# Block-by-block waits for streamed weights, and another order on ScalarE and VectorE, in an 8-core decoder trunk

**Trace summary.** How to read it: one execution, slowest core, us unless ns; L and a number is a source line. 1 busy time by engine, 2 the same in 40 slices (tenths; PEclk the granted TensorE clock), 3 DMA queues, 4 the chain that set the end, 5 groups by cost and what they waited for, 6 DMA issues and landing times.

```text
span 2156.0 us, 30636 instructions; the slowest of 8 cores (2142.4 to 2156.0 us)
## 1 busy us (share of the span) xinstructions
PE 2062.1 (96%) x10810; PEld 1034.0 (48%) x10810; DVE 1092.2 (51%) x1738; ACT 836.0 (39%) x1338; POOL 81.8 (4%) x154
## 2 busy tenths in 40 slices
PE   5999989999899899999999999999999999999996
PEld 2565756665544444444444444444434344444442
DVE  3548475313773857531384465741167375753137
ACT  3463054212655306421274522631166450642125
POOL 0000000000000000000000000000000000000000
PEclk9999999999999999999999999999999999999998
DMA  8334434534343353454576334444343344335332
GB/s 189 61 60 99 88 59 70 98 59 83 66 79 59 88 98 59 72 96 75 109 171 164 59 79 75 87 83 78 59 79 70 59 97 78 60 69 98 69 58 79
DMA packets 36663, 180.00 MB, mean 83 GB/s; under 512 B 3362, under 2 KB 6562, under 8 KB 18594
## 3 DMA queue, kind: packets, MB, share of 16 engines
q0 software_dynamic: 22624, 147.87, 38.1%
q1 hardware_dynamic: 13348, 29.09, 4.1%
q10 hardware_dynamic: 544, 1.08, 0.2%
HBM read 309.11 MB, written 12.58 MB: 149 GB/s over the span
## 4 chain that ended last, share of the span: by engine, by line
PE 86%; DMA 4%; DVE 4%; issue 3%; ACT 2%; DVEq 0%; ACTq 0%; SPq 0%; POOLq 0%
PE PS L358 66%; PE PS L375 10%; PE PS L442 6%; DMA WB<-wst 2%; PE PS L395 1%; PE PS L444 1%; PE PS L482 1%; DMA XB<-xT 1%; DMA U2B<-bvrow 1%; DMA XA<-xT 1%; DVE S L1086 1%; PE PS L453 0%; DVE XA L1256 0%; ACT U1A L669 0%; PE PS L401 0%
## 5 line engine op out<-in xcount | busy, mean ns | idle before, releaser
L358 PE MATMUL PS<-U0A,WB 128*128 128x512 bf16 (+2 forms) x2304 | 402.2, 333 | 0.8 <-ACT U4B L712 0.6
L358 PE MATMUL PS<-U0B,WB 128*128 128x512 bf16 x1792 | 395.6, 379 | 5.1 <-ACT U56B L740 5.1
L358 PEld LDWEIGHTS PS<-U0A,WB 128*128 128x128 bf16 x2304 | 223.5, 98 | 164.6 <-issue 2.9
L358 PEld LDWEIGHTS PS<-U0B,WB 128*128 128x128 bf16 x1792 | 173.6, 98 | 209.1 <-issue 6.6
L786 ACT ACTIVATE TMP<-PS 128x512 f32<-128x512 f32 (+1 forms) x256 | 151.0, 599 | 247.9 <-PE PS L358 222.7
L669 ACT ACTIVATE U1A<-PS 128x512 f32<-128x512 f32 (+1 forms) x64 | 37.2, 600 | 423.4 <-PE PS L375 216.8
L1506 POOL DMA_DIRECT2D WB<-wst x138 | 73.9, 536 | 1934.3 <-PE PS L358 1284.8
L358 PE MATMUL PS<-U3A,WB 128*128 128x512 bf16 (+1 forms) x640 | 118.2, 338 | 0.0
L358 PE MATMUL PS<-U3B,WB 128*128 128x512 bf16 x512 | 117.7, 379 | 0.0
L1223 DVE TENSOR_TENSOR U1A<-U1A 128x512 bf16<-128x512 f32 (+3 forms) x64 | 44.1, 690 | 98.4 <-ACT U1A L669 98.4
L358 PE MATMUL PS<-U2A,WB 128*128 128x512 bf16 (+1 forms) x480 | 93.3, 343 | 0.0
(11 more groups left out here) (206 smaller groups left out, 2770.3 us busy)
## 6 DMA issues: line engine op xcount, KB each, us to landing
WB<-wst POOLq DMA_DIRECT2D x132, 1024.0 KB, 9.3
wfold<-WB SPq DMA_DIRECT2D x4, 1024.0 KB, 4.2
outT<-XA SPq DMA_DIRECT2D x16, 256.0 KB, 3.5
outT<-XB SPq DMA_DIRECT2D x16, 256.0 KB, 6.1
WB<-wfold POOLq DMA_DIRECT2D x4, 1024.0 KB, 6.3
WB<-wst POOLq DMA_DIRECT2D x6, 512.0 KB, 6.0
XB<-xT SPq DMA_DIRECT2D x4, 512.0 KB, 13.0
U2A<-wsT SPq DMA_DIRECT2D x4, 512.0 KB, 6.0
```

The source lines that it names most:

```text
L358: m = e.matmul(PS[:, bk, 0:w], WB[:, b, k * kstride + fi * 128: k * kstride + (fi + 1) * 128], rhs(k, c0, c0 + w), start=(k == 0), stop=(k ...
```

**Old kernel.**

| what | value |
|---|---|
| time, median of 3 (lowest to highest) | 2158.5 us (2156.14 to 2161.95) |
| profiled execution: own time / span of the slowest core | 2157.85 us / 2156.0 us |
| spans of the 8 cores | 2142.4 to 2156.0 us |
| TensorE (PE) busy | 2062.1 us, 96% |
| VectorE (DVE) / ScalarE (ACT) / GpSimd (POOL) busy | 1092.2 / 836.0 / 81.8 us |
| mean granted TensorE clock of the cores | 0.989 to 0.991 |
| chain of waits that ended last | PE 86%, DMA 4%, DVE 4%, issue 3%, ACT 2% |

**Task.**

```python
h = rmsnorm(x, pre_mix_g[i])
proj = h @ w_in[i] + b_in[i]                       # 1024 -> 5120: z, u, v, two gates
z = proj[..., :1024]
uv = jax.nn.gelu(proj[..., 1024:3072])
gates = jax.nn.sigmoid(proj[..., 3072:]).reshape(B, S, 2, D)
u, v = uv[..., :1024], uv[..., 1024:]
ya = pool_mixer(z, pool_w[i], pool_scale[i]) @ w_pa[i]
yb = sgu_mixer(u, v, sgu_ln_g[i], sgu_ln_b[i], sgu_w_s[i], sgu_b_s[i]) @ w_pb[i]
merged = gates[:, :, 0] * ya + gates[:, :, 1] * yb
x = x + rmsnorm(merged @ w_o[i], post_mix_g[i])
h = rmsnorm(x, pre_ffn_g[i])
f = jnp.square(jax.nn.relu(h @ w_ff1[i])) @ w_ff2[i]
x = x + rmsnorm(f, post_ffn_g[i])
gate = jax.nn.sigmoid(x @ w_ple_gate[i])
e = p[i] @ w_ple_proj[i]
x = x + rmsnorm(gate * e, post_ple_g[i])
```

**Change tried.** Three things. On TensorE, `ple`, `fold` and `v_stage` ask for each weight block where its first product is issued, not for all at their start. On ScalarE and VectorE the lists are put in another order: in the first pass the normalised heads of stream B go ahead of the set-up of the v bias; the z evacuations of B, the pooling of B's last group and A's SGU gates around the fold, the squares and ReLUs at the start of the MLP, and the gates, squares and copies of the embedding change places. `vn` takes several chunks. The work itself, the tiles and the loads are the same.

```diff
-            def v_stage(s, p, b0, b1):
+            def v_stage(s, p):
...
-                    for half, b in enumerate((b0, b1)):
+                    for half in range(2):
+                        b = block(p, V0 + half)
...
-            def fold(p, bp, bs):
-
+            def fold(p):
+
+                bp = block(p, POOLW)
                 q.wait_ge(*dFold(p, 7))
                 for half in range(2):
+                    bw = block(p, PA0 + half)
...
-                                             WB[:, bs[half], (g * 2 + dc) * 512:(g * 2 + dc + 1) * 512],
+                                             WB[:, bw, (g * 2 + dc) * 512:(g * 2 + dc + 1) * 512],
...
-            def ple(s, p, b, between):
+            def ple(s, p, between):
                 g = SPAN[p][s]
 
                 def proj(oc):
+                    b = block(p, PROJ)
                     q.wait_ge(*s_p[s](p, 0))
...
-                side("G", mG, s, p, 0, b[0], xb, ready, ends, g.cbs, between)
+                side("G", mG, s, p, 0, block(p, GATE0), xb, ready, ends, g.cbs, between)
                 for oc in range(4):
                     proj(oc)
-                rows("G", mG, s, p, 4, b[2], xb, ready, ends, g.cbs, after=proj)
+                rows("G", mG, s, p, 4, block(p, GATE1), xb, ready, ends, g.cbs, after=proj)
...
-                bs = [block(p, GATE0), block(p, PROJ), block(p, GATE1)]
-                ple(A, p, bs, lambda: sums(B, p, FFO))
-                ple(B, p, bs, lambda: sums(A, p, PLE))
+                ple(A, p, lambda: sums(B, p, FFO))
+                ple(B, p, lambda: sums(A, p, PLE))
...
ScalarE, heads of the later passes
-                    rs_ln(B, p, PRE)
-                    z(A, p, 2)
-                    rs_exp(B, p, PRE)
-                    z(A, p, 3)
+                    rsqrt(B, p, PRE)
+                    z(A, p, 2, 3)
...
ScalarE, first pass
-                vn(A, p, 0)
-                ga(B, p, 0, 1)
-                vn(A, p, 1)
-                ga(B, p, 2, 3)
+                    ga(B, p, 0, 1, 2, 3)
+                    vn(A, p, 0, 1)
+                else:
+                    vn(A, p, 0)
+                    ga(B, p, 0, 1)
+                    vn(A, p, 1)
+                    ga(B, p, 2, 3)
...
ScalarE, gates
-                z(B, p, 4)
+                z(B, p, 4, 5, 6)
                 ga(B, p, 4, 5)
-                z(B, p, 5)
+                z(B, p, 7)
                 ga(B, p, 6, 7)
-                gb(B, p, 0)
-                z(B, p, 6, 7)
-                gb(B, p, 1, 2, 3)
+                gb(B, p, 0, 1, 2, 3)
...
ScalarE, start of the MLP
-                squares(A, p, EPSN, 5, 6, 7)
                 relu(A, p, 0, 1, 2)
+                squares(A, p, EPSN, 5)
+                relu(A, p, 3)
+                squares(A, p, EPSN, 6, 7)
                 h_copy(B, p, 0)
-                relu(A, p, 3, 4, 5)
+                relu(A, p, 4, 5)
...
ScalarE, embedding
-                gate(A, p, 0, 1)
-                squares(A, p, PLE, 0, 1)
-                x_copy(B, p, 0, 1, 2)
-                gate(A, p, 2, 3)
+                gate(A, p, 0, 1, 2)
+                squares(A, p, PLE, 0)
+                x_copy(B, p, 0)
+                gate(A, p, 3)
+                squares(A, p, PLE, 1)
+                x_copy(B, p, 1, 2)
+                gate(A, p, 4)
                 x_copy(B, p, 3)
-                gate(A, p, 4)
...
VectorE, heads of the first pass
+                    h_norm(B, 0, *range(8))
                     bias_setup()
-                    h_norm(B, 0, *range(8))
...
VectorE, around the fold
                 sgu_gate(A, p, 4, 5)
-                pool(B, p, 7)
                 sgu_gate(A, p, 6, 7)
                 if p < L:
                     for n in range(8):
                         fold_copy(p, n)
                 sgu_gate(B, p, 4, 5)
                 sgu_gate(B, p, 6, 7)
+                pool(B, p, 7)
...
VectorE, start of the MLP
                 mul(B, p, MIX, 0)
+                relu_sq(A, p, 0, 1)
+                add(B, p, MIX, 0)
+                relu_sq(A, p, 2)
                 sq_add(A, p, EPSN, 5)
-                add(B, p, MIX, 0)
+                relu_sq(A, p, 3)
+                mul(B, p, MIX, 2)
                 sq_add(A, p, EPSN, 6)
-                relu_sq(A, p, 0, 1, 2, 3)
-                mul(B, p, MIX, 2)
```

More of the change, by code:

```diff
@@ L481, in proj @@
                         for bk, (c0, w) in zip(bks, g.cbs):
-                            m = e.matmul(PS[:, bk, 0:w], WB[:, b[1], kc * 1024 + oc * 128: kc * 1024 + (oc + 1) * 128],
+                            m = e.matmul(PS[:, bk, 0:w], WB[:, b, kc * 1024 + oc * 128: kc * 1024 + (oc + 1) * 128],
                                          PB[s][:, kc, c0 - g.r[0]:c0 - g.r[0] + w], start=(kc == 0), stop=(kc == 1))
@@ L541, in tensor_program @@
                 for s in (A, B):
-                    v_stage(s, p, block(p, V0), block(p, V1))
+                    v_stage(s, p)
                     in_rows("GA", mGA, aGA, s, GA0, 0)
@@ L551, in tensor_program @@
                 if p < L:
-                    fold(p, block(p, POOLW), [block(p, PA0), block(p, PA1)])
+                    fold(p)
                 in_rows("GB", mGB, aGB, B, GB1, 4, after=lambda i: sgu_head(B, p, i))
@@ L757, in v_norm, with vn @@
                 e.activation(out=RSTD[:], in_=RSTD[:], func=AF.Exp, scale=-0.5).then_inc(aVr.hit(p, 1), 1)
-            def vn(s, p, c):
+            def vn(s, p, *every):
                 q.wait_ge(*dNmr(p, 0))
-                e.activation(out=S[s].vn(c), in_=S[s].vt(c), func=AF.Identity, scale=RSTD[:, s, c + 1:c + 2],
-                             bias=NMR[:, s, c + 1:c + 2]).then_inc(aN[s].hit(p, c - SPAN[p][s].c0), 1)
+                for c in every:
+                    e.activation(out=S[s].vn(c), in_=S[s].vt(c), func=AF.Identity, scale=RSTD[:, s, c + 1:c + 2],
+                                 bias=NMR[:, s, c + 1:c + 2]).then_inc(aN[s].hit(p, c - SPAN[p][s].c0), 1)
             def h_copy(s, p, *every):
```

**Forecast.** TensorE, busy 96% of the span, was taken to set the end, so only its gaps could be filled. Savings of 19.2 + 6 + 5 + 5.1 + 3.0 = 38.3 us gave 2120 us, range 2106 to 2138.

**After the run.** The edit saved 2.4% of the run time.

The changed kernel takes 2107.85 us (median; 2105.71 to 2109.17) against 2158.96 us (2156.14 to 2161.95): 51.1 us less, a ratio of 0.9762 with a 95% interval of 0.9745 to 0.9779.

The account below looks back on a forecast made before the run.

Parts of the forecast that it names:

- The main cause: TensorE at the embedding: asking for the third block where it is used saves 15.6 + 3.6 = 19.2 us.
- the sums of stream B: After the embedding: they and dependent VectorE and ScalarE work come earlier by nearly as much; little returns as new wait.
- The low clock: Slow TensorE products behind the embedding's wait: about 1.2 us in each of three passes, 3.6 us.
- The gates ahead of squares and copies: Embedding: frees the banks for which TensorE waits 7.8 us; 6 us counted.
- The heads of stream B ahead of the bias: First pass: B's heads no longer stand behind the bias set-up, a wait of 6.1 us; 5 us counted.
- The allowance for the GELUs that still need the bias: First pass: of the heads' 6.1 us only 5 counted, since stream B's GELUs still need that bias.
- The z evacuations and the fold: TensorE's waits for z evacuations give 5.1 us, and the fold, with its late pooling, 3.0 us.
- The way to the other side: TensorE without pauses gets a lower clock, stretching its 2062 us by 64, less 38: about 2185 us; chance slower 0.03.
- The 0.96: Mean granted TensorE clock assumed for the slower outcome, instead of 0.99.

**Why the forecast held, and what it left out.**

The forecast was 2120 us (2106 to 2138) from a sum of 38.3 us; the kernel took 2107.85 us, 51.1 less than before: inside the range, close to its lower end. The causes were the ones forecast; the sum was 13 us short.

**The main cause.** TensorE waited, ahead of each of the four embeddings, for the last of three weight blocks, whose load starts only when the second-last output block of the MLP has been read; the first product needs another block. With these waits alone put back into the changed kernel it took 2127.0 us, 19.1 more, and the median core's span (the median of the eight cores' spans, over all executions that count for the ratio) was 17.8 us longer. Moved alone in the old kernel they gave a ratio of 0.9899 (0.9874 to 0.9923), 21.8 us, and 18.0 by the median core's span. The forecast said 19.2: 15.6 of idle time and 3.6 of low clock after it. That the sum agrees so closely is in part luck, for its two terms were off in opposite ways: with the waits back, idle time grew by 12.7 us and the rest of TensorE's span, by slower products, by 6.5 (means of the eight cores). The 15.6 were read on the slowest core, whose four waits were the longest; on the seven others they came to 12.5 to 14.0 us. The forecast also said that the sums of stream B would come earlier too, so that little would come back as a new wait. That held: with the waits moved alone the wait for the gates was 7.8 us, as before, and in the changed kernel the sums themselves wait 1.7 us longer (13.8 against 13.0 us and 4.6 against 3.7).

**The low clock was the term that was too small.** The forecast's sum of 38.3 holds 34.7 us of idle time and 3.6 of low clock, the latter behind three of the embedding's waits only. Measured on the mean of the eight cores, idle time fell by 33.4 us and the rest of TensorE's span by 12.5. (The idle time agrees by offset: the embedding's was put too high, and two waits of the fold and the start of the MLP were left out.) Slow products stood behind other gaps as well: 32 products took 9.81 us after the wait for the heads, where 31 of them took 6.85 in the change; 16 took 3.63 instead of 1.96 after the longest wait for the gates, and 8 took 1.92 instead of 1.06 at the embedding of the first pass, which the forecast left without this term (timeline of TensorE on the slowest core, before and then after):

```profile
537.32 1.92 PE L375 MATMUL PS<-U2A,WB 128*128 128x264 bf16 x8 [4.15 <-DMA WB<-wst]
```

```profile
520.73 1.06 PE L375 MATMUL PS<-U2A,WB 128*128 128x264 bf16 x8
```

**The gates ahead of squares and copies**, forecast 6 us: with ScalarE's old order there the kernel took 2113.03 us, 5.2 more; the median core's span was 5.8 longer, and stream B's products in the last embedding (median of the cores, one execution of each kernel) began 7.3 us later. The size was right.

**The heads of stream B ahead of the bias**, forecast 5 us: with the old order put back the last embedding began 4.0 us later by the same mark, the median core's span was 4.0 longer and the time was 2110.11 us. The allowance for the GELUs that still need the bias was right in kind: they hold TensorE for 1.86 us.

**The z evacuations and the fold**, forecast 5.1 + 3.0 = 8.1 us, were put a little too low. With all of it put back the kernel took 2116.6 and 2117.23 us in two runs, 9.1 more; the median core's span was 10.3 longer and the last embedding began 11.0 us later. The forecast counted only the fold's wait for the SGU bank behind the pooling, 3.0 us. Two more waits of the fold stood in the same view of the kernel before (waits of TensorE), and went with it:

```profile
PE PS L469 <- DMA WB<-wst: 2.6, 2, 1.5
...
PE PS L469 <- DVE WB L1175: 1.6, 2, 1.0
```

The first is the wait for the weight blocks, the other that for the fold's own copies; 0.5 us of the latter is left after the change.

**Left out of the sum:** the order of squares and ReLUs in the first pass. With the old order back the last embedding began 1.8 us later, and the median core's span was 1.4 longer; the gap there is 3.60 us against 1.44.

**The way to the other side**, a lower clock for a busier TensorE, did not come: the cores' mean granted clock rose from 0.989 to 0.991 before to 0.996 and 0.997, as the low stretches here follow idle time. The 0.96 that it was priced with was an assumption that no run shows.

**What stays open.** The five parts, put back one at a time, make 43.1 of the 44.9 us by which the last embedding began earlier, but that rests on one execution of each kernel. By the median core over all executions that count they make 39.3 of 45.6 us, and by the time 36.0 of 51.1. Whether the rest comes from the parts together or from what was not tried alone (the block waits of the v projection, which were 0.3 us in all on the slowest core before, a reciprocal root ahead of two z evacuations, the normalised v chunks) was not tested. The time fell by more than the median core's span because it is that of the slowest core: that one stood 4.6 to 12.3 us above the median core before and 2.7 to 5.7 after. In the profiled execution before, the distance from the first core to the last grew from 6.4 us at the first v products to 13.8 at the last embedding, against 3.9 and 6.3 after; the slowest core had the longest waits at the embedding, 15.6 us in all. Why they were longest there was not tested.

**To carry to other kernels.**

Wait for each streamed block at the product that reads it: a wait for a group of blocks costs the latest of them, even when the first product needs another. Where one engine sets the end, read each of its gaps with the speed of the instructions behind it, and free its banks before doing the side work of the stage. When parts of a change are smaller than the interval of the time, compare a fixed mark late in the traces, over all cores, and the span of the median core over several executions: a mark from one execution had the five parts add up better than they do.

**What the runs showed of the hardware.**

A gap mostly costs more than its length. In the changed kernel with the embedding waits back, 4.75 us of idle time were followed by eight products in 3.50 us instead of 1.89, with a granted clock of 0.51 over two microseconds: that is the lower of TensorE's levels, 1.2 of 2.4 GHz. The Trainium skill, page "TensorE: Matmul & The Clock Gate", section "HAM oscillation — how this bites in real kernels", tells of a kernel whose waits for transfers bring the clock down again and again, so that the products behind each wait run slow; this trace agrees, by the 3.50 us beside the 1.89.

It is not so behind every gap, and the length of the gap alone does not tell. Before the change and with the waits back, the eight cores show 48 such gaps at the embeddings of the second to fourth pass, 2.98 to 5.65 us long. Behind 43 of them the eight products took 2.30 to 3.57 us; behind the other five, 3.19 to 4.01 us long, they took 1.89, as on core 7 of the kernel before (timeline of TensorE):

```profile
1065.12 1.89 PE L375 MATMUL PS<-U2A,WB 128*128 128x512 bf16 x8 [4.01 <-issue]
```

What sets the two kinds apart was not tested.

The scatter of the cores' starts is as large as some parts of the change: with the heads back, the first products of stream B began at 43.86 us on core 0 and, in the row below, at 39.99 on core 5 (timeline of TensorE).

```profile
39.99 8.63 PE L375 MATMUL PS<-U0B,WB 128*128 128x512 bf16 x32 [5.62 <-DVE U0B L1024]
```
